# Gated delta rule scan in a float32 transformer kernel: w and q of a chunk in one stationary operand, one product with the state

### Which function is being tuned?

```python
def step(state, inp):
    qn, kn, un, wn, gn, qkn = inp
    v_new = un - wn @ state
    o = (qn * jnp.exp(gn)[..., None]) @ state + qkn @ v_new
    g_last = gn[..., -1:]
    state = state * jnp.exp(g_last)[..., None] + jnp.einsum('bhck,bhcv->bhkv', kn * jnp.exp(g_last - gn)[..., None], v_new)
    return state, o
```

### Which lines change?

For each pair of heads a buffer g_qw holds, head by head, q of chunk 1, w of chunks 1 and 2, q of chunks 2 and 3, and w of chunk 3, so that w and q of any chunk are 128 adjacent columns, with w in the half where the chunk's rows of U lie. One product with the state then gives both, w in one half of bank 0's partitions and q in the other. ScalarE fills the buffers: w straight from PSUM in two activations for each pair of heads (before: one activation for all of w), q from its place in g_cv in two activations for each pair of heads (new). The first pair's w is copied where w was copied before; the rest comes one slot later, behind the copy of u, and the second count of uw_copied now comes behind all of it. VectorE and ScalarE both wait for the one product.

```diff
-        g_wT = at(6192, HG, NT, P)
+        g_qw = [at(o, 2, 3 * P) for o in (11312, 12336)]
...
+                def w_beside_q(b):
+                    w_ps = mx[:, 2 + b, :].rearrange("p (c s) -> p c s", s=S)
+                    A(g_qw[b][:, :, CHUNK:3 * CHUNK], w_ps[:, :, CHUNK:3 * CHUNK], ACT.Copy)
+                    return A(g_qw[b][:, :, 5 * CHUNK:6 * CHUNK], w_ps[:, :, 3 * CHUNK:4 * CHUNK], ACT.Copy)
...
                 act.wait_ge(sg("uw_ready"), 2 * g + 1)
-                A(g_wT[:, :, :, :].rearrange("p (b c) t s -> p b (c t s)", b=2), mx[:, 2:4, :], ACT.Copy) \
-                    .then_inc(sg("uw_copied"), 1)
+                w_beside_q(0).then_inc(sg("uw_copied"), 1)
                 yield
                 act.wait_ge(sg("uw_ready"), 2 * g + 2)
                 A(g_V[0:CHUNK, :, :],
                   mx[0:CHUNK, 0:2, :].rearrange("p b (c t d) -> p (b c) t d", t=NT, d=HD)[:, :, 0, :],
                   ACT.Copy).then_inc(sg("v_ready"), 1)
-                A(g_U[:, :, :, :].rearrange("p (b c) t d -> p b (c t d)", b=2), mx[:, 0:2, :], ACT.Copy) \
-                    .then_inc(sg("uw_copied"), 1)
+                A(g_U[:, :, :, :].rearrange("p (b c) t d -> p b (c t d)", b=2), mx[:, 0:2, :], ACT.Copy)
+                w_beside_q(1)
+                for b in range(2):
+                    q = g_q[:, 2 * b:2 * b + 2, :]
+                    A(g_qw[b][:, :, 0:CHUNK], q[:, :, CHUNK:2 * CHUNK], ACT.Copy)
+                    last = A(g_qw[b][:, :, 3 * CHUNK:5 * CHUNK], q[:, :, 2 * CHUNK:4 * CHUNK], ACT.Copy)
+                last.then_inc(sg("uw_copied"), 1)
                 yield
                 yield
                 for n in range(1, 4):
                     t, r = n // 2, slice(CHUNK * (n % 2), CHUNK * (n % 2) + CHUNK)
-                    act.wait_ge(sg("scan_ready"), 6 * g + 2 * n)
+                    act.wait_ge(sg("scan_ready"), 3 * g + n)
                     if n == 1:
                         act.wait_ge(sg("vb_ready"), g + 1)
+                    q_at = slice(0, CHUNK) if n % 2 else slice(CHUNK, P)
                     for h in range(HG):
-                        last = A(g_o[r, t, h, :], mx[r, 1, h * HD:(h + 1) * HD], ACT.Copy,
+                        last = A(g_o[r, t, h, :], mx[q_at, 0, h * HD:(h + 1) * HD], ACT.Copy,
                                  scale=tok[r, G_E, t, hs + h:hs + h + 1])
...
                         for h in range(HG):
-                            last = MM(mx[:, 0, h * HD:(h + 1) * HD], g_wT[:, h, t, :], g_S[:, h, :],
-                                      start=True, stop=True)
-                        last.then_inc(sg("scan_ready"), 1)
-                        for h in range(HG):
-                            last = MM(mx[r, 1, h * HD:(h + 1) * HD], g_q[:, h, t * P + r.start:t * P + r.stop],
+                            last = MM(mx[:, 0, h * HD:(h + 1) * HD], g_qw[h // 2][:, h % 2, (n - 1) * P:n * P],
                                       g_S[:, h, :], start=True, stop=True)
                         last.then_inc(sg("scan_ready"), 1)
...
-                    dve.wait_ge(sg("scan_ready"), 6 * g + 2 * n - 1)
+                    dve.wait_ge(sg("scan_ready"), 3 * g + n)
                     dve.wait_ge(sg("uw_copied"), 2 * g + 2)
```

### What did one profiled run look like?

The page is one execution under the profiler, slowest core; times in us unless marked ns, Lnnn a source line. Parts: engine busy times, 40 slices in busy tenths (PEclk is TensorE's granted clock), DMA queues, the critical chain, the costliest instruction groups (busy, mean ns, idle before and its releaser), DMA issues.

```text
span 2763.1 us, 34857 instructions
## 1 busy us (share of the span) xinstructions
PE 2720.4 (98%) x12740; PEld 2258.0 (82%) x12740; DVE 1752.6 (63%) x2196; ACT 1286.1 (47%) x1600; POOL 86.4 (3%) x105
## 2 busy tenths in 40 slices
PE   8999999999999999999999999999999999999998
PEld 7888887888888888888888888888788888888886
DVE  5555767765688567576578766775575555555556
ACT  5554645444455444344445455445354444444442
POOL 1000110100000000000000000000000000000000
PEclk9999999999999999999999999999999999999999
DMA  8754554546767666666666576676655655666663
GB/s 242 239 173 138 145 153 134 161 135 200 225 195 195 191 191 195 193 194 191 193 191 191 190 163 182 189 180 200 191 169 169 193 167 189 196 175 185 173 210 122
DMA packets 261459, 504.82 MB, mean 183 GB/s; under 512 B 16441, under 2 KB 25193, under 8 KB 260289
## 3 DMA queue, kind: packets, MB, share of 16 engines
q1 hardware_dynamic: 256448, 486.73, 59.2%
q0 software_dynamic: 4704, 16.03, 2.5%
q10 hardware_dynamic: 160, 0.04, 0.0%
HBM read 498.66 MB, written 4.08 MB: 182 GB/s over the span
## 4 chain that ended last, share of the span: by engine, by line
PE 94%; ACT 2%; DVE 2%; DMA 1%; issue 1%; ACTq 0%; DVEq 0%; POOL 0%
PE acc L295 54%; PE acc L301 27%; PE acc L1849 1%; PE acc L1848 1%; PE acc L1847 1%; ACT arena L535 1%; DVE w_lo L270 1%; ACT w_hi L262 1%; PE mx L341 1%; PE mx L508 1%; PE mx L516 0%; DVE arena L2226 0%; DMA res<-in_x 0%; PE acc L2063 0%; PE acc L2060 0%
## 5 line engine op out<-in xcount | busy, mean ns | idle before, releaser
L270 DVE TENSOR_TENSOR w_lo<-raw,w_hi 128x1024 fp32r<-128x1024 f32 x916 | 1121.5, 1227 | 935.8 <-ACT w_hi L262 920.2
L262 ACT ACTIVATE w_hi<-raw 128x1024 fp32r<-128x1024 f32 x916 | 968.7, 1059 | 1331.9 <-PE acc L301 1259.1
L295 PE MATMUL acc<-w_hi,lt_b_hi 128*128 128x512 f32 x1792 | 705.2, 394 | 0.2 <-DVE lt_b_lo L2607 0.2
L295 PE MATMUL acc<-w_hi,lt_b_lo 128*128 128x512 f32 x1792 | 697.6, 389 | 0.0
L295 PE MATMUL acc<-w_hi,lt_a_hi 128*128 128x512 f32 x1664 | 658.5, 396 | 0.0
L295 PE MATMUL acc<-w_hi,lt_a_lo 128*128 128x512 f32 x1664 | 651.0, 391 | 0.0
L301 PE MATMUL acc<-w_lo,lt_b_hi 128*128 128x512 f32 x1792 | 479.2, 389 | 0.0
L301 PE MATMUL acc<-w_lo,lt_a_hi 128*128 128x512 f32 x1664 | 446.9, 390 | 1.5 <-DVE w_lo L270 1.5
L295 PEld LDWEIGHTS acc<-w_hi,lt_b_hi 128*128 128x128 f32 x1792 | 336.5, 188 | 70.8 <-issue 2.1
L295 PEld LDWEIGHTS acc<-w_hi,lt_b_lo 128*128 128x128 f32 x1792 | 336.6, 188 | 70.2 <-issue 1.9
L301 PEld LDWEIGHTS acc<-w_lo,lt_b_hi 128*128 128x128 f32 x1792 | 336.4, 188 | 70.2
(11 more groups left out here) (395 smaller groups left out, 1586.3 us busy)
## 6 DMA issues: line engine op xcount, KB each, us to landing
raw<-in_ret_w_in SPq DMA_DIRECT2D x192, 512.0 KB, 3.8
raw<-in_w_in SPq DMA_DIRECT2D x168, 512.0 KB, 3.6
raw<-in_w_up SPq DMA_DIRECT2D x128, 512.0 KB, 3.8
raw<-in_w_down SPq DMA_DIRECT2D x128, 512.0 KB, 4.6
raw<-in_fox_w_in SPq DMA_DIRECT2D x128, 512.0 KB, 4.5
raw<-in_ret_w_out SPq DMA_DIRECT2D x64, 512.0 KB, 4.2
raw<-in_w_o SPq DMA_DIRECT2D x32, 512.0 KB, 4.7
raw<-in_fox_w_out SPq DMA_DIRECT2D x32, 512.0 KB, 4.7
```

The source lines that it names most:

```text
L262: nc.scalar.activation(w_hi[:, r % 4], raw[:, slot, 2 * half:2 * half + 2, :], ACT.Copy).then_inc(hi_ready, 1)
L270: nc.vector.tensor_tensor(w_lo[:, r % 4], raw[:, slot, 2 * half:2 * half + 2, :], w_hi[:, r % 4].bitcast(F32), ALU.subtract) \
L295: nc.tensor.matmul(acc[par][t][:, :], lt[p][:, kt, t * P:(t + 1) * P], w_hi[:, r % 4, k, :], start=(kt == 0 and p == 0), stop=False)
```

### How fast was the old version?

| | before |
|---|---|
| median of 3 runs | 2764.66 us (2764.23 to 2766.76) |
| the profiled execution's own time | 2764.76 us |
| its span in the profile | 2763.1 us |
| TensorE matmul (PE) busy | 2720.4 us, 98% |
| TensorE weight load (PEld) busy | 2258.0 us, 82% |
| VectorE (DVE) busy | 1752.6 us, 63% |
| ScalarE (ACT) busy | 1286.1 us, 47% |
| chain that ended last | PE 94%, ACT 2%, DVE 2%, DMA 1%, issue 1% |
| granted TensorE clock, mean | 0.995 of full speed |

### What did the forecast say?

The prediction took TensorE to set the pace in the scan. Six slots, each 1.19 us shorter, save 7.1 us, with ScalarE's added work inside its slack: 2757.8 us, range 2755.2 to 2761.0.

### Faster or slower?

New time over old: 0.9965, so close to no change.

| | before | after |
|---|---|---|
| median of 7 runs each | 2766.34 us (2764.14 to 2769.45) | 2756.57 us (2754.49 to 2760.86) |
| the profiled execution's own time | 2764.76 us | 2760.86 us |
| its span in the profile | 2763.1 us | 2759.2 us |
| PE busy | 2720.4 us | 2716.8 us |
| PEld busy | 2258.0 us | 2255.2 us |

After over before is 0.9965, 95% interval 0.9955 to 0.9976: faster by 0.24 to 0.45%, 6.6 to 12.4 us. The profiled execution of after is the slowest of its seven runs, so the two profiled spans, 3.9 us apart, are not the measure of the change.

What follows compares the result with a forecast made beforehand.

Steps and rivals of the forecast that it cites:

- 7.1 us saved: TensorE's six scan slots without separate q products: each falls from 2.00 to 0.81 us, 1.19 us less, 7.1 us together.
- The other way to count: Same six scan slots: only the stretch of the q products goes, 1.02 us each, 6.1 us together.
- time taken off TensorE comes off the end almost whole: In the scan TensorE goes between products without a wait; the largest wait from 380 to 600 us, 2.2 us, stands elsewhere.
- six ScalarE activations of 2 to 3 us: On ScalarE after the copy of u: end near 406 us, next w_hi slips about 1.5 us, 2 us of slack remain.
- neither reader gets the product later: At the joint product in the scan: VectorE and ScalarE both read it no later than before.
- The way to slower: ScalarE's copies and shared bank 0 reading make six slots wait some 2.2 us, 13 against 7 saved: 2771 us; slower, chance 0.03.

### Why the prediction held

The main cause of the gain: TensorE, which never waits in the scan, no longer issues the separate q products. A scan slot fell from 2.00 to 0.81 us in each of six slots, and the two scans from 24.32 to 20.70 us each, 7.24 us together. With the separate products put back into the changed kernel, the layout kept, the scan took 24.32 us again and the ratio to before was 0.9995 (0.9986 to 1.0003); with the products left out of the kernel before and no layout at all, it took 20.70 us and the ratio was 0.9974 (0.9964 to 0.9985).

- Forecast: 7.1 us saved, from 2.00 us for a slot less the 0.81 us that eight full-width matmuls and the return to the stream took elsewhere. Measured: 0.81 us, and 7.24 us in the two scans. The other way to count, taking away only the 1.02 us from the start of the q products to the stream, would have given 6.1 and was too low: the 64-column set also delayed its neighbours. Pricing what stays by a like set elsewhere in the trace caught that, subtracting the removed line did not: in the kernel before, the q products start 0.98 us after the w products, and not 0.81.
- Forecast: time taken off TensorE comes off the end almost whole. That held in the timed runs: the ratio 0.9965 (0.9955 to 0.9976) is 6.6 to 12.4 us, a range that contains 7.24. In the one profiled execution of the changed kernel 3.6 us were given back by two spells at the lower granted clock and a wait for w_lo (VectorE's remainder of a granule) 0.7 us longer. Whether the change makes such spells likelier is not settled by one trace of each kernel. The first stands also in the trace of the kernel with the q products left out (0.91 from 460 to 480 us), and in none of the three kernels that issue a second set of products; the second stands also in that of the kernel before with q products of 128 columns instead of 64 (0.87 from 740 to 760 us). The timed runs, at least 6.6 us faster, leave little room for a steady loss of that size. And executions differ without any change: those of the kernel before went from 2760.16 to 2771.68 us, and its first scan slot began at 408.20 us in its trace, at 402.21 in that of the kernel with 128 columns, though their instructions are the same up to the q products of that slot.
- Forecast: six ScalarE activations of 2 to 3 us, ending near 406 us, with the next w_hi (ScalarE's rounded copy of a weight granule) slipping 1.5 us and 2 us of slack left. This term was mis-sized, on the careful side: they took 1.5 us (402.73 to 404.26), fitted into idle time that was there, w_hi did not slip, and the slack was 3.7 us. The durations of the smaller activations were guessed from copies of 1024 columns; in the copies of q, 128 columns cost 0.2 us and 256 columns 0.3 us between starts.
- Forecast: neither reader gets the product later. VectorE subtracts 2.61 us after the slot's start, 2.60 before; ScalarE reads q 1.34 us after it, 2.10 before. That earlier reading brought nothing, since with the products put back, and their reader still released early, the scan was as long as before.
- The way to slower, six waits of 2.2 us in the scan, did not come: no wait of TensorE stands there.

The forecast, 2757.8 us, is 1.2 us above the measured 2756.57, and that closeness is in part luck. It was an absolute time, 6.9 us below the first median of before, 2764.66 (its own saving of 7.1 us would give 2757.6). The later runs put before at 2765.78 to 2766.34, and the medians differ by 9.8 us where the scans show 7.24; the low base and the larger difference partly made up for each other. Whether the remaining 2.5 us are more than spread stays open. The interval does not ask for them, and no stretch of the traces shows them; the changed kernel with the products put back lay 2.4 us below before, in an interval that includes no change.

### What carries over to other kernels?

Two products with the same moving operand whose stationary operands are half used can share one pass: here the second product became free on TensorE, 1.2 us a slot, as the layout fell to an engine with idle time and was ready 3.7 us early. Price a removal by what a like set costs elsewhere in the same trace, not by the duration of the lines that go. Where the expected gain is below the spread of the runs, compare a stretch that no clock spell disturbs: the scan took 24.32 us in both traces with the separate q products of 64 columns and 20.70 us in both without them, while executions of one and the same kernel scattered over 11.5 us, more than the gain.

### What did the runs show of the hardware?

- Narrower was dearer: eight matmuls with 64 stationary columns between sets of 128 took 0.30 us more a slot than eight with 128 columns (2.00 against 1.70 us). The Trainium skill, page "TensorEngine Tiling (Array Packing)", section "Key Properties", says "Mode switching requires drain", that is, TensorE has to run empty when the tiling changes; the trace agrees in so far as time is lost both ahead of the narrow set, 0.09 us, and from it to the stream, 0.21 us. The loads of the stationary operands fit a drain: behind the narrow set the load for the stream stood idle for 0.17 us, and no idle time is listed there behind the wide one. That the drain is the reason is argued, not shown.
- Like waits were followed by unlike clocks: after TensorE had stood for 2.23 us near 475 us, the granted clock fell in the profiled execution of the changed kernel (0.91 from 460 to 480 us) and stayed at 1.00 in that of the kernel before, with the same wait of 2.23 us. It fell there also in the kernel with the q products left out (a wait of 2.25 us), and not in the changed kernel with the products put back (2.22 us).
